# The last FFN with its half products in another order, and its third output part as eight plain tiles

## The edit

The list of pairs is put into another order: the first pair of the next part comes ahead of the output pairs of a part. The sums of pair q+1 are made at the start of pair q, in place of those of pair q+2 in its course. On GpSimd the splits of a finished chunk are put between those of the next pair's weights, and the first sum of an even chunk ahead of them. The output of the third part is no longer four pairs of seven products with 256 columns, three 128-row chunks each, but eight plain tiles of 512 columns with six chunks each; its chunks need no sums `t13` and `t42`, and its weight tiles are loaded and split while the last pair runs. The start of the stage and the squares for the final norm are put in order to match.

```diff
+
 PAIRS = [x for p, n in enumerate(PARTS)
-         for x in ([("in", p, c) for c in range(0 if p else STD_TILES // 2, n)]
-                   + [("out", p, m) for m in range(0, DC, 2)])]
-half_width = lambda q: PARTS[PAIRS[q][1]] // 2 * P if PAIRS[q][0] == "out" else 4 * P
+         for x in ([("in", p, c) for c in range(1 if p else STD_TILES // 2, n)]
+                   + [("in", p + 1, 0)] * (p + 1 < len(PARTS))
+                   + [("out", p, m) for m in range(0, DC, 2)] * (p + 1 < len(PARTS)))]
+assert len(PAIRS) % 2 == 0 and PAIRS[-1][0] == "in"
...
-            if kind == "in":
-                return chunk_of(p, n) - 1 if n else None
-            return None if n else chunk_of(p + 1, 0) - 1
+            return chunk_of(p, n) - 1 if kind == "in" else None
 
         block = ctx.enter_context(nc.Block())
...
+                if n < SLOTS:
+                    q = len(PAIRS) - 2 + n // 2
+                    sp.wait_ge(lo_by_pool, 4 * q + 3 + n % 2)
+                    sp.wait_ge(s_sum, 4 * q + 4)
+                else:
+                    sp.wait_ge(lo_done, TAIL + n + 1 - SLOTS)
+                sp.dma_start(w_raw[:, n % SLOTS, 0:PARTS[-1] * P], t["ff_tail1"][n]).then_inc(raw_in[n % SLOTS], 16)
...
-            def half_lo_parts(q):
-
-                for j in LO_BY_POOL:
+            def half_lo_parts(q, *blocks):
+
+                if q >= len(PAIRS):
+                    return
+                for j in blocks:
                     pool.wait_ge(s_hi, BLOCKS * q + j + 1)
                     pool.tensor_tensor(left_block(w_lo, q, j), left_raw(q, j), left_block(w_hi, q, j).bitcast(F32),
                                        ALU.subtract).then_inc(lo_by_pool, 1)
-            def chunk_lo_and_sums(c):
-
-                done, row = 4 * (c // 2), (c - 1) % 8
+            def second_sums(c):
+
+                done = 4 * (c // 2)
                 pool.wait_ge(z_made, c + 1)
...
-                z_lo(row, slice(0, T), t13[:], ft_hi, ft_lo, done + 3)
-                z_lo(row + 1, slice(0, T), z_pair[1][:], f_hi, f_lo, done + 2)
-                z_lo(row + 1, slice(0, T), t42, ft_hi, ft_lo, done + 4)
+
+            def second_lo(c, which):
+
+                done, row = 4 * (c // 2), (c - 1) % 8
+                if which == 0:
+                    z_lo(row, slice(0, T), t13[:], ft_hi, ft_lo, done + 3)
+                elif which == 1:
+                    z_lo(row + 1, slice(0, T), z_pair[1][:], f_hi, f_lo, done + 2)
+                else:
+                    z_lo(row + 1, slice(0, T), t42, ft_hi, ft_lo, done + 4)
...
-            half_lo_parts(0)
+            second_sums(1)
+            for i in range(3):
+                second_lo(1, i)
+            half_lo_parts(0, *LO_BY_POOL)
             chunk_lo_and_t1(2)
...
             for q, (kind, p, n) in enumerate(PAIRS):
                 c = chunk_made_before(q)
-                if c is not None and c % 2:
-                    chunk_lo_and_sums(c)
-                if q + 1 < len(PAIRS):
-                    half_lo_parts(q + 1)
-                if c is not None and c % 2 == 0:
+                if c is None:
+                    half_lo_parts(q + 1, *LO_BY_POOL)
+                elif c >= Z_TAIL:
+                    tail_chunk_lo(c)
+                    half_lo_parts(q + 1, *LO_BY_POOL)
+                elif c % 2 == 0:
                     chunk_lo_and_t1(c)
+                    half_lo_parts(q + 1, *LO_BY_POOL)
+                else:
+                    second_sums(c)
+                    half_lo_parts(q + 1, LEFT_A11, LEFT_S3)
+                    second_lo(c, 0)
+                    half_lo_parts(q + 1, LEFT_A12)
+                    second_lo(c, 1)
+                    second_lo(c, 2)
+                    half_lo_parts(q + 1, LEFT_A22)
+            tail_lo(0)
+            tail_lo(1)
+            tail_lo(2)
+            tail_chunk_lo(FC - 1)
+            for n in range(3, DC):
+                tail_lo(n)
...
                 for q, (kind, p, n) in enumerate(PAIRS):
                     c = chunk_made_before(q)
-                    odd = c is not None and c % 2
-                    if odd:
+                    odd = c is not None and c % 2 and c < Z_TAIL
+                    last = q + 1 == len(PAIRS)
+                    if c is not None:
                         chunk_hi(c)
                     if kind == "in":
                         copy_half(q, LEFT_A11, 0, p1, 2)
-                        half_hi(q + 1, 0)
+                        half_hi(q + 1, 0, 1)
+                        if last:
+                            tail_hi(0)
                         if odd:
                             sums_hi(c, 0)
-                        half_hi(q + 1, 1)
+                        copy_half(q, LEFT_S1, 3, p5, 1)
+                        half_hi(q + 1, 2)
                         if odd:
                             sums_hi(c, 1)
-                        elif c is not None:
-                            chunk_hi(c)
-                        copy_half(q, LEFT_S1, 3, p5, 1)
-                        half_hi(q + 1, 2, 3)
-                        copy_a21(q + 2)
+                        half_hi(q + 1, 3)
+                        if last:
+                            tail_hi(1)
                         copy_half(q, LEFT_S2, 0, u2, 5)
-                        half_hi(q + 1, 4)
                         r = of_kind(q)
                         if r:
                             act.wait_ge(z_made, chunk_of(p, n))
                         act.wait_ge(combined, 5 * r + 3)
                         act.activation(gate_back, c22, ACT.Silu).then_inc(gated, 1)
+                        half_hi(q + 1, 4, 5)
+                        if last:
+                            tail_hi(2)
                         act.wait_ge(combined, 5 * r + 4)
                         act.activation(gate_front, c21, ACT.Silu).then_inc(gated, 1)
-                        half_hi(q + 1, 5, 6)
+                        copy_a21(q + 2)
...
+                chunk_hi(FC - 1)
+                tail_hi(3)
+                act.wait_ge(ft_lo_done, 2 * Z_TAIL + PARTS[-1])
+                out("out12", stat)
...
                 for q, (kind, p, n) in enumerate(PAIRS):
                     r = of_kind(q)
                     half = lambda j: v.wait_ge(half_done, BLOCKS * q + j + 1)
                     if kind == "in":
                         done = lambda i: v.wait_ge(combined, 5 * r + i)
+                        left_sum(q + 1, 0, 1, 2, 3)
                         half(LEFT_S1)
                         v.wait_ge(copied, 3 * r + 2)
...
                             v.wait_ge(z_made, chunk_of(p, n))
                         v.tensor_tensor(c11, bank[1][:, 0:H], p1, ALU.add).then_inc(combined, 1)
-                        left_sum(q + 2, 0, 1)
                         half(LEFT_S2)
                         v.wait_ge(copied, 3 * r + 3)
                         done(1)
                         v.tensor_tensor(c22, bank[0][:, 0:H], t7, ALU.add).then_inc(combined, 1)
                         half_lo(q + 1, LEFT_S2)
-                        left_sum(q + 2, 2)
                         half(LEFT_A22)
                         v.tensor_tensor(c21, bank[2][:, 0:H], u2, ALU.add).then_inc(combined, 1)
                         half(LEFT_S4)
...
-                        v.wait_ge(ft_lo_done, 4 * (c // 2))
+                        z_free(c)
                         v.wait_ge(gated, 2 * r + 2)
                         v.tensor_tensor(z[:, FRONT], c11, gate_front, ALU.mult)
                         done(5)
                         v.tensor_tensor(z[:, BACK], c12, gate_back, ALU.mult).then_inc(z_made, 1)
                         half_lo(q + 1, LEFT_S4)
-                        left_sum(q + 2, 3)
                         continue
 
                     def update(c, cols, b, before=None):
...
 
+                    left_sum(q + 1, 0)
                     half(LEFT_A11)
                     update(n, FRONT, 0)
+                    left_sum(q + 1, 1)
                     half(LEFT_S3)
                     update(n + 1, BACK, 2)
+                    left_sum(q + 1, 2)
                     half(LEFT_S1)
                     update(n + 1, BACK, 3, 2)
+                    left_sum(q + 1, 3)
                     half_lo(q + 1, LEFT_S1)
                     half(LEFT_A12)
                     update(n, FRONT, 1, 1)
-                    left_sum(q + 2, 0, 1)
                     half(LEFT_S2)
                     update(n, BACK, 0)
                     v.wait_ge(x_part, 8 * r + 3)
...
                     half(LEFT_S4)
                     update(n, BACK, 3, 5)
                     half_lo(q + 1, LEFT_S4)
-                    left_sum(q + 2, 3)
-                    if p == len(PARTS) - 1:
-                        if n == DC - 4:
-                            prepare(int(stat[1]))
-                        add_square(stat, n, in_bank=c_all[:, T:])
-                        if n < DC - 2:
-                            add_square(stat, n + 1, in_bank=c_all[:, T:])
```

(142 more changed lines are left out.)

25 lines of the change are left out of this document (9 added, 16 removed).

## What the kernel has to compute

```python
D_MODEL, SEQ = 1024, 512
D_FF = -(-8 * D_MODEL // (3 * 256)) * 256          # 2816 = 22 chunks of 128

def swiglu(h, w_in, w_out):
    gate, up = jnp.split(h @ w_in, 2, axis=-1)
    return (jax.nn.silu(gate) * up) @ w_out
...
        x = x + g2[:, None, :] * swiglu(h, w_ffn_in[i], w_ffn_out[i])
    shf, scf = jnp.split(c_act @ w_ada_final + b_ada_final, 2, axis=-1)
    return modulate(rmsnorm(x, final_norm_g), shf, scf)
```

## Where the time went without the edit

| | before |
|---|---|
| median of 3 runs | 1710.9 us (1709.65 to 1711.53) |
| the profiled execution's own time | 1716.17 us |
| its span in the profile | 1714.4 us |
| mean granted TensorE clock | 0.976 of full speed |
| busy: PE, PEld, DVE, ACT, POOL | 1631.3, 1372.8, 1002.9, 679.9, 819.8 us |

### One profiled run, no edit

The page is one execution under the profiler, slowest core; times in us unless marked ns, Lnnn a source line. Parts: engine busy times, 40 slices in busy tenths (PEclk is TensorE's granted clock), DMA queues, the critical chain, the costliest instruction groups (busy, mean ns, idle before and its releaser), DMA issues.

```text
span 1714.4 us, 23953 instructions
## 1 busy us (share of the span) xinstructions
PE 1631.3 (95%) x8298; PEld 1372.8 (80%) x8298; DVE 1002.9 (58%) x1650; ACT 679.9 (40%) x1066; POOL 819.8 (48%) x496
## 2 busy tenths in 40 slices
PE   8999989999999999999999999999998889789887
PEld 6785778878788888888888888888887889779876
DVE  6899778876663434433563533516357467557556
ACT  6333534344443222222433323323334545554544
POOL 5998243342434444344524333334244654765662
PEclk9999999999999999999999999999999989999988
DMA  9352376375456575565523232222231223233211
GB/s 384 103 200 62 99 252 233 132 271 175 160 197 210 182 258 196 172 211 178 185 63 109 76 95 74 81 89 86 62 89 59 75 87 99 74 87 92 82 59 65
DMA packets 65468, 234.03 MB, mean 137 GB/s; under 512 B 7265, under 2 KB 7265, under 8 KB 65121
## 3 DMA queue, kind: packets, MB, share of 16 engines
q1 hardware_dynamic: 65376, 232.82, 40.9%
HBM read 230.69 MB, written 2.10 MB: 136 GB/s over the span
## 4 chain that ended last, share of the span: by engine, by line
PE 42%; issue 24%; POOL 22%; DVE 7%; ACT 2%; DMA 1%; POOLq 0%; DVEq 0%; ACTq 0%
PE bank L1971 13%; PE bank L1972 13%; PE bank L1973 13%; POOL w_lo L563 11%; POOL w_lo L570 2%; POOL cv_acc L648 2%; POOL ft_lo L576 1%; POOL f_lo L576 1%; DVE mods_ring L1334 1%; DVE f_lo L1358 1%; POOL cv_y L630 1%; POOL diag L642 1%; POOL sq L642 1%; PE bank L2002 1%; PE bank L2006 1%
## 5 line engine op out<-in xcount | busy, mean ns | idle before, releaser
L563 POOL TENSOR_TENSOR w_lo<-w_raw,w_hi 128x1024 fp32r<-128x1024 f32 x208 | 500.3, 2412 | 700.7 <-ACT w_hi L704 689.2
L1971 PE MATMUL bank<-h_hi,w_hi 128*128 128x512 f32 (+1 forms) x1168 | 437.9, 375 | 29.9 <-DVE over_h_lo L1760 23.3
L1973 PE MATMUL bank<-h_hi,w_lo 128*128 128x512 f32 (+1 forms) x1168 | 434.2, 372 | 0.0
L1972 PE MATMUL bank<-h_lo,w_hi 128*128 128x512 f32 (+1 forms) x1168 | 433.9, 371 | 0.0
L704 ACT ACTIVATE w_hi<-w_raw 128x1024 fp32r<-128x1024 f32 x204 | 214.7, 1052 | 190.6 <-PE bank L1973 173.8
L1971 PEld LDWEIGHTS bank<-h_hi,w_hi 128*128 128x128 f32 x1168 | 221.6, 190 | 71.2 <-POOL w_lo L570 24.3
L1972 PEld LDWEIGHTS bank<-h_lo,w_hi 128*128 128x128 f32 x1168 | 221.9, 190 | 38.4 <-issue 1.2
L1973 PEld LDWEIGHTS bank<-h_hi,w_lo 128*128 128x128 f32 x1168 | 222.1, 190 | 37.6
L570 POOL TENSOR_TENSOR w_lo<-w_raw,w_hi 128x512 fp32r<-128x512 f32 (+1 forms) x90 | 112.8, 1255 | 139.3 <-ACT w_hi L1014 139.3
L1971 PE MATMUL bank<-f_hi,w_hi 128*128 128x512 f32 (+1 forms) x472 | 171.7, 364 | 3.6 <-POOL f_lo L576 1.7
L1334 DVE CUSTOM_DVE_ANT_0 mods_ring<-mods_ring,c_all 128x1024 f32<-128x1024 f32 x144 | 168.7, 1216 | 8.6 <-DMA mods_ring<-w_mods_in 7.6
(11 more groups left out here) (349 smaller groups left out, 2956.4 us busy)
## 6 DMA issues: line engine op xcount, KB each, us to landing
mods_ring<-w_mods_in SPq DMA_DIRECT2D x152, 512.0 KB, 5.9
w_raw<-ff_in_in SPq DMA_DIRECT2D x88, 512.0 KB, 3.6
w_raw<-ret_in SPq DMA_DIRECT2D x64, 512.0 KB, 3.5
w_raw<-ff_out_in SPq DMA_DIRECT2D x32, 512.0 KB, 3.6
w_raw<-cv_ab_in SPq DMA_DIRECT2D x16, 512.0 KB, 6.8
w_raw<-ff_tail_in SPq DMA_DIRECT2D x16, 384.0 KB, 3.0
w_raw<-cv_g_in SPq DMA_DIRECT2D x8, 512.0 KB, 4.2
w_raw<-cv_out_in SPq DMA_DIRECT2D x8, 512.0 KB, 3.6
```

Of the source, the lines that this page charges most:

```text
L563: pool.tensor_tensor(w_lo[:, s, :], w_raw[:, s, :], w_hi[:, s, :].bitcast(F32), ALU.subtract).then_inc(lo_done, 1)
L1971: pe.matmul(out, w_h, m_h, start=start, stop=False, skip_group_check=onto)
L1972: pe.matmul(out, w_h, m_l, start=False, stop=False, skip_group_check=onto)
L1973: return pe.matmul(out, w_l, m_h, start=False, stop=stop, skip_group_check=onto)
```

## Timing with the edit

| | before | after |
|---|---|---|
| median | 1710.28 us (1707.06 to 1711.53, 4 runs) | 1628.41 us (1627.58 to 1630.62, 4 runs) |
| profiled execution, its span | 1716.17, 1714.4 us | 1630.62, 1628.8 us |
| mean granted TensorE clock | 0.976 | 0.994 |

The two profiled executions are 85.6 us apart, since the one of the kernel before was slower than the median.

The account below looks back on a forecast made before the run. The prediction took TensorE, with the most work in the last FFN, to be held up by GpSimd in input pairs. Savings of 34 + 6 + 8 = 48 us from 1710.9 gave 1663 us, between 1645 and 1686.

Parts of the forecast that it names:

- What the input pairs wait for: Last FFN: TensorE waits up to 3.8 us for GpSimd's first weight split; putting it ahead makes it about 3.9 us earlier.
- The rates before: Last FFN before the change: 12.5 us for an input pair, 10.1 us for an output pair with PE busy throughout.
- The new rate: Input pairs after the change: 10.6 us each, GpSimd having close to 9 us of work; 18 pairs times 1.9 is 34 us.
- The output pairs: First output pair of a part, now behind an input pair hiding the last chunk's splits: 6 of 11.5 us of waits gained.
- The third output part: Some 42 us as 252 half-width matmuls, 31 us as 144 full-width; 8 us gained with an exposed square and update.
- The way to the other side: VectorE's sums at a pair's head stall both engines if weights land late: 1734 us; slower by over 0.2% given 0.05.

## Afterwards

### Why the prediction was right in direction and too small

**The main cause.** The kernel got faster by 81.9 us because TensorE hardly waits any more in the last FFN, and the largest part of its waiting came from one place in VectorE's list. In the middle of an input pair VectorE formed the weight sums of the pair after next, ahead of the addition that empties the bank the next pair writes first. Its first sum waited up to 3.9 us until GpSimd had split, and so released, a buffer, and the addition behind it waited along. Moving these four sums of each input pair to the end of VectorE's list in the kernel before, and nothing else, took 38.4 us off (ratio 0.9774, 0.974 to 0.9808) and brought the 18 input pairs from 225.6 to 186.9 us; all of the change brings them to 175.7 us. The Trainium skill, PSUM — Partial Sum Buffer, section Engine vs sequencer instructions, says that the queues of ScalarE, VectorE and GpSimd are strictly first in, first out; the trace agrees: in the pair that was looked at VectorE is idle for 3.86 us, and for the last 3.2 us of it the addition in its list had all it needs.

**What the input pairs wait for: wrong, and it is the step that failed.** The prediction said that "what the input pairs wait for is GpSimd": its first split of the next pair's weights, which stood behind the three activation splits. Putting that split first was to be the gain, and the new place of VectorE's sums was counted only as a risk. With the sums in VectorE's list moved in the kernel before, and GpSimd's list as it was, TensorE waited for that split 2.6 us in all, never more than 0.5 us; with GpSimd's list alone put back in the changed kernel, the input pairs take 178.7 us in place of 175.7, and the kernel's ratio (0.9519) is no worse than that of the change. GpSimd's order does matter, but by its second weight split, which VectorE's sum waited for: with both lists put back the input pairs take 217.5 us, with VectorE's alone 190.7. The long waits needed both old lists, so either new list takes most of them away. By way of the wrong wait the forecast thus priced GpSimd's order at 34 us, where it is worth 26.8 us with VectorE's list old and 3 us with it new. The step came from the waits of the weight loads, which name GpSimd's split; the waits of the matmuls name VectorE's addition (23.3 us in eight waits in the kernel before), and that addition ended later, at 1373.36 against 1370.27 us in the pair that was looked at.

**The rates before: right.** Input pairs were read as 12.5 us each and measure 12.53 (225.6 over 18). Output pairs were read as 10.1 us with TensorE busy throughout; six of the eight take 9.8 to 10.3 us, and after the change all eight take 9.7 to 9.8, so a little waiting was hidden in that rate.

**The new rate: mis-sized.** 10.6 us were expected for an input pair, since GpSimd has close to 9 us of work in one; it is 9.76 us, with matmuls of 256 columns starting 0.116 us apart without a wait. GpSimd, busy for 87% of that stretch (8.5 us of a pair), did not slow TensorE down there. 18 pairs times 2.77 us is 49.9, not 34.

**The output pairs: 18.4 us, not 6.** The 11.5 us of waits for a chunk's splits lie in three first output pairs, and two of these were 17.8 us long against 9.8 us after: 5.0 us of waits and 2.9 to 3.0 us of slower matmuls in each. The forecast counted only the waits here, and only half of them. Putting back the old list of pairs alone cost 10 us (ratio 0.9583); putting back the lists of the three engines alone brought 7.4 us back in the output pairs.

**The clock.** The forecast's rates for the input pairs hold the slower matmuls without naming them. In the 26 pairs that both kernels have, steps of over 0.3 us between the starts of two matmuls (each less a normal step of 0.116 us) sum to 48.4 us before, and steps of 0.15 to 0.3 us to another 18.7 us; after, both are zero. The pair that ends with a wait of 3.8 us and the pair behind it, in the kernel before (window, length, busy time by engine, granted clock, DMA):

```profile
1357.60:1373.51 15.91, 10.63 (x87) 10.11 (x85) 7.24 (x15) 7.58 (x17) 12.33 (x12) 1.00 0.17 56
1373.51:1384.90 11.39, 11.39 (x84) 11.39 (x85) 7.83 (x16) 6.75 (x15) 5.17 (x4) 0.85 0.39 108
```

In the second, matmuls start 0.12 us apart at first, then fifteen times 0.21 to 0.22 us apart, then 0.12 again. The Trainium skill, TensorE: Matmul & The Clock Gate, Part 1, says that the clock has two levels, 1.2 and 2.4 GHz, set by how busy the array has been; the two step widths are close to its two levels, at 1.8 times one another.

**The third output part: 7.0 us for 8, partly by luck.** It took 40.6 us for 42 and takes 33.6 us for 31, so the plain tiles gave 7 us and not 11. The other 3 us of the forecast's sum, lost to a square and an update behind the last tile, did not come either: the end behind the last matmul got 2.9 us shorter.

**Not counted at all:** the start of the stage, 7.9 us, where one wait of 5.5 us of TensorE for a product of VectorE is gone, and with it the ten steps of 0.42 to 0.56 us in place of 0.23 behind it. The start, the plain tiles and the end were not tried by themselves, so their 17.8 us are read from the two traces alone.

**The way to the other side** was that VectorE's sums at the head of a pair would hold up its additions when weights land late. Weights land 3.6 us after their issue at the median in both kernels, and no wait of TensorE in a pair is left.

### What to carry to other kernels

An engine that works its list in order passes a wait on to all that stands behind: put what only prepares later work behind what frees a buffer for the busiest engine. Where two views name different releasers for one wait, compare the ends of both in the timeline before pricing either; the later one is what a change has to move, and what that one waits for in turn may be the other engine after all. And look for slower matmuls behind a wait on TensorE before pricing it by its length alone.

### What the runs showed of the hardware

In the kernel before, six waits of 3.5 to 3.8 us ahead of a pair were each followed by another 1.5 to 2.4 us lost to matmuls 0.21 to 0.22 us apart, at granted clocks of 0.78 to 0.85 for the pair behind; in the case looked at this began about 1 us after work had resumed. It does not follow every such wait: with the old lists of VectorE and GpSimd in the changed kernel, the pairs behind three of seven waits of that length had a granted clock of 1.00. In the run with only VectorE's sums moved, where TensorE's waits in the eight input pairs shown were 1.4 us at most, their granted clock was 1.00.
